# Neighbourhood attention of an encoder layer: blocks of one grid row by 64 columns against blocks of 4 by 16 queries with strips of 32 key columns

## The edit

A block is now 4 rows by 16 columns of queries, again 64 of two heads, and takes a strip of 32 key columns in 8, 12, 12 or 8 rows: 256 or 384 keys. The meta keys' scores lie in the same bank as the others, and their share of the values is one matmul for four blocks. v is turned from copies by strip. The projections are cut into eight pieces with two banks in turn (v, then k, then q), with the turning of v between the pieces; q, k, v tiles, weights and bias have two buffers, and three blocks of the pair before stay in flight over a projection. The loops over pairs are unrolled. The bias tile is filled with a large negative number by GpSimd, and a pair's bias comes in 96 transfers of 16 partitions by 8 rows by 32 elements, 48 issued by SyncE and 48 by GpSimd; VectorE adds the column mask in twelve parts a pair.

```diff
+N_BLK = 16
+STRIP = (0, 8, 24, GRID_W - 32)
+KEY_ROW = (0, 0, 4, 8)
+KEY_ROWS = (8, 12, 12, 8)
+WINDOW = 32
+SPAN = META + 12 * WINDOW
+BIAS_AT = (0, META + 8 * WINDOW, META + 8 * WINDOW, 2 * META + 20 * WINDOW)
+BIAS_W = 3 * META + 28 * WINDOW
+LAG = 3
...
-        w = sb("w_qkv", [P, DC, 3, P])
-        bias = sb("bias", [P, DRS, GRID_W])
+        w = sb("w_qkv", [P, 2, DC, 3, P])
+        bias = sb("bias", [P, 2, 4, BIAS_W])
...
+        def bias_parts(p, half):
+            for kind, r0, k0 in ((0, 0, 0), (1, 4, 0), (3, 12, 8)):
+                for qr in range(4):
+                    q = r0 + qr
+                    start = min(max(q - KR // 2, 0), ROWS - KR)
+                    at = BIAS_AT[kind] + META + (start - k0) * WINDOW
+                    for c in range(4):
+                        a = NDH * half + 16 * qr
+                        yield (bias[a:a + 16, p % 2, c, at:at + KR * WINDOW].rearrange("p (r k) -> p r k", k=WINDOW),
+                               io["bias"][p, NDH * half + 16 * c:NDH * half + 16 * c + 16, start - q + KR - 1:start - q + 2 * KR - 1,
+                                          STRIP[c]:STRIP[c] + WINDOW])
+        def bias_load(eng, p, half):
+            eng.wait_ge(bias_zero, 2)
+            if p >= 2:
+                eng.wait_ge(biased, N_BLK * (p - 1))
+            for dst, src in bias_parts(p, half):
+                eng.dma_start(dst, src).then_inc(bias_in[half][p % 2], 16)
...
+            weights(0)
+            bias_load(sp, 0, 0)
+            weights(1)
+            bias_load(sp, 1, 0)
+            for p in range(NPAIR):
+                if p + 2 < NPAIR:
+                    weights(p + 2)
+                    bias_load(sp, p + 2, 0)
+                out(p)
...
+        @block.gpsimd
+        def _(g):
+            g.memset(bias[:, :, :, :].rearrange("p k c n -> p (k c n)"), -BIG).then_inc(bias_zero, 1)
+            g.wait_ge(bias_zero, 1)
...
+            for p in range(NPAIR):
+                bias_load(g, p, 1)
...
+            def score(n):
+                p = n // N_BLK
+                r, c, w_ = cells(n)
+                pe.wait_ge(piece_in, NP * p + 7 + r // 2)
+                if n >= 2:
+                    pe.wait_ge(biased, n - 1)
+                keys = kT[:, p % 2, META:L].rearrange("p (r c) -> p r c", c=GRID_W)
+                q = qb[:, p % 2, n % N_BLK, :]
+                pe.matmul(bank[n % 2][:, 0:META], q, kT[:, p % 2, 0:META], start=True, stop=True, skip_group_check=True)
+                pe.matmul(bank[n % 2][:, META:META + w_], q, keys[:, KEY_ROW[r]:KEY_ROW[r] + KEY_ROWS[r], STRIP[c]:STRIP[c] + WINDOW],
+                          start=True, stop=True, skip_group_check=True).then_inc(scored, 1)
...
+            def values(G):
+                p, r = G // 4, G % 4
+                pe.wait_ge(pt_in, 4 * G + 4)
+                pe.wait_ge(vt_in, 5 * p + 5)
+                if G:
+                    pe.wait_ge(o_in, G)
+                pe.matmul(bank[4][:, :], vt[0:META, p % 2, 0, :], ptm[:, G % 2, :, :].rearrange("m c q -> m (c q)"), start=True, stop=False,
+                          skip_group_check=True)
+                for c in range(4):
+                    for j in range(KEY_ROWS[r] // 4):
+                        ins = pe.matmul(bank[4][:, P * c:P * c + P], vt[:, p % 2, 1 + 4 * (KEY_ROW[r] // 4 + j) + c, :],
+                                        pt[:, 4 * (G % 2) + c, P * j:P * j + P], start=False, stop=True, skip_group_check=True)
+                ins.then_inc(pv, 1)
+            for i in range(NP):
+                piece(0, i, 0)
+                piece(0, i, 1)
+                if i >= 3:
+                    turn_v(0, i - 3)
+            for n in range(NB + LAG + 2):
+                if n < NB:
+                    score(n)
+                if LAG <= n < NB + LAG:
+                    turn_p(n - LAG)
+                if n >= LAG + 4 and (n - LAG) % 4 == 0:
+                    values((n - LAG) // 4 - 1)
+                p, t = n // N_BLK + 1, n % N_BLK
+                if p < NPAIR and t == N_BLK - 1:
+                    for i in range(NP):
+                        piece(p, i, 0)
+                        piece(p, i, 1)
+                        if i >= 3:
+                            turn_v(p, i - 3)
...
+            def mask(p, c):
+                for half in range(2):
+                    v.wait_ge(bias_in[half][p % 2], 16 * N_PARTS * (p // 2) + 16 * N_PARTS)
+                for kind in (0, 1, 3):
+                    a, rows = BIAS_AT[kind] + META, KEY_ROWS[kind]
+                    part = bias[:, p % 2, c, a:a + rows * WINDOW].rearrange("p (r k) -> p r k", k=WINDOW)
+                    v.tensor_tensor(part, part, colmask[:, c, :].unsqueeze(1).to_broadcast([P, rows, WINDOW]), ALU.add).then_inc(bias_ok, 1)
...
+            for c in range(4):
+                mask(0, c)
+            for n in range(NB + LAG + 2):
+                if n < NB:
+                    scores(n)
+                if 1 <= n <= NB:
+                    norm(n - 1)
+                if n >= LAG + 4 and (n - LAG) % 4 == 0:
+                    copy_o((n - LAG) // 4 - 1)
+                p, t = n // N_BLK + 1, n % N_BLK
+                if p < NPAIR and t >= 12:
+                    mask(p, t - 12)
```

More of the change, by code:

```diff
@@ L61 @@
 _CONST = [("ident", P), ("ones", P), ("incl", 2 * P), ("sib", LEVELS * P), ("side", LEVELS * P), ("last", P),
-          ("first", P), ("before", P), ("colmask", GRID_W), ("mlow", 64), ("bit", LEVELS), ("nobit", LEVELS),
+          ("first", P), ("before", P), ("colmask", 4 * 32), ("mlow", 64), ("bit", LEVELS), ("nobit", LEVELS),
           ("eps", 8), ("blk", NBLK), ("eidx", NE), ("gidx", NG), ("iota", P), ("code", 2 * TT),
@@ L115, in constants @@
     inside = (col[None, :] >= start[:, None]) & (col[None, :] < start[:, None] + KC)
-    put("colmask", np.tile(np.where(inside, 0.0, -BIG), (2, 1)))
+    put("colmask", np.stack([np.tile(np.where(inside, 0.0, -BIG)[16 * k:16 * k + 16, STRIP[k]:STRIP[k] + 32], (8, 1))
+                             for k in range(4)], 1))
     put("eps", np.tile([LN_EPS, 4 * NORM_EPS, NORM_EPS, -0.5 * np.log(GD), 0, 0, 0, 0], (P, 1)))
@@ L448, in neighbourhood @@
         ident = con[:, C_AT["ident"][0]:C_AT["ident"][1]]
-        colmask = con[:, C_AT["colmask"][0]:C_AT["colmask"][1]]
-        WIN = KR * GRID_W
+        colmask = con[:, C_AT["colmask"][0]:C_AT["colmask"][1]].rearrange("p (c k) -> p c k", k=WINDOW)
         SCALE = NDH ** -0.5
-        first_row = [min(max(r - KR // 2, 0), ROWS - KR) for r in range(ROWS)]
-        first_bias = [first_row[r] - r + KR - 1 for r in range(ROWS)]
-        v_from = [0] + [META + P * m for m in range(TT)] + [META + GRID_W + P * m for m in range(TT - 1)]
@@ L457, in neighbourhood @@
-        v_tile = lambda row, j: 1 + row // 2 + j if row % 2 == 0 else 1 + TT + row // 2 + j
-        w = sb("w_qkv", [P, DC, 3, P])
-        bias = sb("bias", [P, DRS, GRID_W])
[L461 to L469, removed]
@@ L470, in neighbourhood @@
-        ptm = sb("probs_meta_T", [META, 2, P])
-        on = sb("o_heads", [P, SEQ])
+        THIRD = -(-L // 3)
+        thirds = [(THIRD * k, min(THIRD, L - THIRD * k)) for k in range(3)]
+        V_ROWS = ((0, 5), (5, 5), (10, 6))
+        v_thirds = [(META * (r > 0) + GRID_W * r, META * (r == 0) + GRID_W * n) for r, n in V_ROWS]
+        PIECES = [(2,) + t for t in v_thirds] + [(1,) + t for t in thirds] + [(0, META, HALF), (0, META + HALF, HALF)]
+        NP = len(PIECES)
+        w = sb("w_qkv", [P, 2, DC, 3, P])
@@ new lines, in neighbourhood @@
+        bias = sb("bias", [P, 2, 4, BIAS_W])
+        qb = sb("q_blocks", [P, 2, N_BLK, P])
+        kT = sb("kT", [P, 2, L])
+        vT = sb("vT_strips", [P, 4, ROWS, WINDOW])
+        vTm = sb("vT_meta", [P, META])
+        vt = sb("v_tiles", [P, 2, 1 + N_BLK, P])
+        s_ = sb("scores", [P, 4, SPAN])
+        nm = sb("minus_max", [P, 4])
+        sm = sb("exp_sum", [P, 4])
+        rs = sb("one_over_sum", [P, 4])
+        pt = sb("probs_T", [P, 8, 12 * WINDOW])
+        ptm = sb("probs_meta_T", [META, 2, 4, P])
@@ L472, in neighbourhood @@
+        on = sb("o_heads", [P, 2, SEQ])
         bank = [ps(f"bank{k}", [P, HALF]) for k in range(8)]
-        w_in, bias_in, bias_ok, q_zero = sem("w_qkv_in"), sem("bias_in"), sem("bias_masked"), sem("q_blocks_zero")
-        proj, qkv_in, v_turned, vt_in = sem("projected"), sem("qkv_in"), sem("v_turned"), sem("v_tiles_in")
+        w_in = [sem(f"w_qkv_in{k}") for k in range(2)]
+        bias_in, bias_ok = [[sem(f"bias{h}_in{k}") for k in range(2)] for h in range(2)], sem("bias_masked")
+        q_zero, bias_zero, proj, piece_in = sem("q_blocks_zero"), sem("bias_cleared"), sem("projected"), sem("piece_in")
@@ L476, in neighbourhood @@
+        v_turned, vt_in = sem("v_turned"), sem("v_tiles_in")
         scored, biased, maxed, exped = sem("scored"), sem("biased"), sem("maxed"), sem("exp_done")
```

(211 more changed lines are left out.)

## The program it belongs to

```python
row_start = np.clip(np.arange(rows) - kr // 2, 0, rows - kr)          # kr = 8
col_start = np.clip(col - kc // 2, 0, GRID_W - kc)                    # kc = 16
col_mask = (col[None, :] >= col_start[:, None]) & (col[None, :] < col_start[:, None] + kc)
...
s_win = jnp.einsum('bqhd,bikhd->bhqik', q_r, k_blk, preferred_element_type=jnp.float32) * scale
bias = rpb[:, dr][:, :, dc_idx].astype(jnp.float32)
s_win = jnp.where(col_mask[None, None, :, None, :], s_win + bias.transpose(0, 2, 1, 3)[None], -jnp.inf)
s_meta = jnp.einsum('bqhd,bmhd->bhqm', q_r, km, preferred_element_type=jnp.float32) * scale
s = jnp.concatenate([s_meta, s_win.reshape(B, H, GRID_W, kr * GRID_W)], axis=-1)
p = jax.nn.softmax(s, axis=-1).astype(v.dtype)
...
return (jnp.einsum('bhqm,bmhd->bqhd', p[..., :N_META], vm)
        + jnp.einsum('bhqik,bikhd->bqhd', p_win, v_blk))
```

## Where the time went without the edit

| | before |
|---|---|
| median of 3 runs | 2,669.83 us (2,666.18 to 2,670.89) |
| profiled execution | 2,682.64 us |
| its span | 2,680.9 us |
| TensorE busy (matmul) | 2,375.9 us, 89% |
| VectorE busy | 1,179.0 us, 44% |
| ScalarE busy | 714.0 us, 27% |
| GpSimd busy | 656.9 us, 25% |
| mean granted TensorE clock | 0.951 |

### Profiler output for the unedited kernel

How to read it: one execution, slowest core, us unless ns; L and a number is a source line. 1 busy time by engine, 2 the same in 40 slices (tenths; PEclk the granted TensorE clock), 3 DMA queues, 4 the chain that set the end, 5 groups by cost and what they waited for, 6 DMA issues and landing times. The chain is left out here.

```text
span 2680.9 us, 27161 instructions
## 1 busy us (share of the span) xinstructions
PE 2375.9 (89%) x9468; PEld 1442.9 (54%) x9468; DVE 1179.0 (44%) x2317; ACT 714.0 (27%) x1718; POOL 656.9 (25%) x616
## 2 busy tenths in 40 slices
PE   4599999888899999999998773999999988999987
PEld 3255655555666666666666651444444454444443
DVE  4341532548777676767776741001212251211115
ACT  4131331433343444444444331000000001111110
POOL 0000000005454555454454620001111211231210
PEclk9799999999899999999999876999999989999999
DMA  4001000011101010111110004323022426888844
GB/s 178 32 24 39 15 23 15 8 59 36 40 24 48 24 48 25 48 36 40 33 48 24 23 18 184 108 72 114 16 67 87 164 95 242 336 330 312 316 187 192
DMA packets 67591, 249.87 MB, mean 93 GB/s; under 512 B 12144, under 2 KB 28848, under 8 KB 53904
## 3 DMA queue, kind: packets, MB, share of 16 engines
q1 hardware_dynamic: 57088, 231.49, 24.0%
q0 software_dynamic: 10384, 16.84, 1.7%
HBM read 230.36 MB, written 36.80 MB: 100 GB/s over the span
## 5 line engine op out<-in xcount | busy, mean ns | idle before, releaser
L823 PE MATMUL gdn_bank<-hT,gdn_w_head 128*128 128x347 f32 (+2 forms) x1408 | 497.3, 499 | 13.8 <-DMA gdn_w_head<-in_w_gdn 10.0
L823 PEld LDWEIGHTS gdn_bank<-hT,gdn_w_head 128*128 128x128 f32 x1408 | 268.0, 199 | 172.9 <-issue 66.2
L2088 PE MATMUL tail_bank<-tail_arena 128*128 128x512 f32 x544 | 243.5, 601 | 2.2 <-DVE tail_arena L1824 1.2
L1938 PE MATMUL tail_bank<-hT,tail_arena 128*128 128x512 f32 x512 | 223.8, 595 | 0.0
L1396 POOL TENSOR_TENSOR gdn_inverse_T_side<-gdn_inverse_T,con 128x512 f32<-128x512 f32 x96 | 158.9, 1658 | 258.4 <-DVE gdn_inverse_T L1282 197.3
L518 PE MATMUL na_bank<-hT,na_w_qkv 128*128 128x512 f32 x384 | 183.6, 617 | 15.5 <-DMA na_w_qkv<-in_w_na 13.6
L1387 POOL TENSOR_TENSOR gdn_M_level_T<-gdn_M_T,con 128x512 f32<-128x512 f32 x112 | 160.2, 1432 | 133.9 <-DVE gdn_M_T L1251 105.4
L2088 PEld LDWEIGHTS tail_bank<-tail_arena 128*128 128x128 f32 x544 | 102.3, 193 | 119.8 <-issue 119.8
L1938 PEld LDWEIGHTS tail_bank<-hT,tail_arena 128*128 128x128 f32 x512 | 97.5, 191 | 120.9 <-issue 120.9
L1681 DVE SCALAR_TENSOR_TENSOR tail_arena<-tail_arena,tail_bank 128x512 f32<-128x512 f32 x32 | 20.6, 684 | 298.4 <-PE tail_bank L1956 298.4
L1444 POOL COPY gdn_meta_k_v<-gdn_k_q 128x16 f32<-128x16 f32 x16 | 3.1, 224 | 575.5 <-DVE gdn_k_q L1189 575.5
(11 more groups left out here) (348 smaller groups left out, 3968.0 us busy)
## 6 DMA issues: line engine op xcount, KB each, us to landing
tail_arena<-in_w_gate_up SPq DMA_DIRECT2D x34, 2048.0 KB, 7.8
tail_arena<-in_w_down SPq DMA_DIRECT2D x34, 1024.0 KB, 11.1
gdn_w_head<-in_w_gdn SPq DMA_DIRECT2D x32, 512.0 KB, 3.9
tail_arena<-in_w_merge SPq DMA_DIRECT2D x16, 1024.0 KB, 5.1
tail_arena<-in_w_merge SPq DMA_DIRECT2D x16, 768.0 KB, 4.5
gdn_decay_rows<-s_rows SPq DMA_DIRECT2D x8, 1024.0 KB, 5.1
gdn_decay_tiles<-s_rows SPq DMA_DIRECT2D x128, 64.0 KB, 3.4
tail_arena<-s_y SPq DMA_DIRECT2D x8, 1024.0 KB, 11.8
```

Of the source, the lines that this page charges most:

```text
L823: ins = pe.matmul(abank(n)[:, 0:hi - lo], w[:, ld % 2, c, :], hT[:, c, lo:hi], start=(c == 0), stop=(c == DC - 1))
L1938: ins = pe.matmul(bank[q][:, :], w_gate[:, DC * q + c, :], hT[:, c, META + HALF * k:META + HALF * k + HALF], start=(c == 0), stop=(c == DC ...
L2088: ins = pe.matmul(bank[2 + b % 2][:, :], xT[:, b % 2, c, :], w_up[b % RING][:, c, :], start=(c == 0), stop=(c == DC - 1))
```

## Measured

The kernel now needs 2.4% less time.

The changed kernel takes 2,604.35 us (median of 4 runs, 2,602.87 to 2,607.05), the kernel before beside it 2,669.32 us: a ratio of 0.9759, 95% interval 0.9742 to 0.9776, 65 us less.

What follows compares the result with a forecast made beforehand. TensorE was taken to bound the attention stage: four pairs at 80 us for 106 save about 100 us, less a 5 us tail and a 15 us first bias wait, net about 80 us. Forecast 2,590 us, range 2,560 to 2,640.

Steps and rivals of the forecast that it cites:

- TensorE bounds the stage: Attention stage: TensorE sets its 424 us, in four pairs of about 106 us.
- the projection with v's turning: Projection of each pair: eight chunks at 41.5 us, with the V transposes fitted in between, 44 us in all.
- the blocks' work: Sixteen blocks a pair on TensorE, at a mean of 320 keys for 512: 33 us a pair.
- The block sum: One block: scores 0.54+0.14, transposes 0.47, values 0.9, about 2.05 us; with mask waiting, 36 us a pair.
- VectorE's adding of the column masks: Last four blocks of each pair: twelve masks give some 3 us of waiting back.
- the first pair wait 15 us for its bias transfers: Stage start: GpSimd's 48 transfers end near 165 to 170 us, projections at 152, a 15 us wait.
- GpSimd's issue: Bias transfers: GpSimd issues one in about 1.0 us, against 0.43 us on SyncE.
- the last tail: After the four pairs of the stage: a tail of 5 us, taken off the saving of about 100 us.
- The way to a slower kernel: Bias transfers costing over twice the forecast: every pair waits, above 110 us, kernel about 2,700 us; chance of slower 0.05.

## Review

### Why the direction and the size were right, and why the gain stopped 14 us short

**The main cause.** The attention stage was bound by TensorE, and the change takes away TensorE work: its time at full clock in the stage falls from 391.6 to 308.6 us, 83 us. Most of that is key columns. A block has a mean of 320 keys in place of 512. With the first and last row group's blocks put up from 256 to 384 keys, all else left, the work grew by 18.9 us, 0.59 us for 128 columns in each of 32 blocks; 192 columns in 64 blocks at that price are 0.59 x 1.5 x 64 = 57 of the 83 us, an estimate. The remaining 26 were not isolated by a run. The traces show where they lie. From the start of a projection to the first scores of that pair it took 48.6 us before (215.30 to 263.94) and 43.6 after (194.13 to 237.72), 5 us in each pair; 1.6 of them were idle time, waits for v's turning, and 3.4 were work, as the separate 16-column meta matmuls went, so some 14 us in four pairs. And the meta keys' values, one matmul for each block before, are one for four blocks. Before, they were busy for 30.7 us:

```profile
L553 PE MATMUL na_bank<-na_probs_meta_T,na_v_tiles 16*128 16x128 f32 x128 | 30.7, 319 | 2.9 <-DVE na_o_heads L617 2.6
```

In one matmul for four blocks they are busy for 18.4 us where the clock holds, 12 us less. What the gain is not: with the pipeline emptied before each projection and refilled behind it, as before, the kernel took only 6.6 us more.

**TensorE bounds the stage, and its work can be priced from the trace of before: right.** The forecast put the projection with v's turning at 44 us (measured 43.6) and the blocks' work at 33 us a pair. Pair two's blocks took 45.5 us (237.72 to 283.19), of which 6.4 were idle and 5.1 lost to the clock: 34 us of work.

**The block sum left out waits and clock: this step failed.** The forecast allowed 36 us a pair for the blocks, with 3 for VectorE's adding of the column masks as the only wait, and measured were 41 to 45 us in the first three pairs and 50 in the last, with the tail. With shorter blocks, VectorE comes nearer to TensorE (28.5 us busy in a pair's blocks against 34 of TensorE's work, where 39.5 stood against 51.0 before, v's turning left out), and the sum of either engine alone is not the time of two that take turns. TensorE makes four blocks' scores and transposes, then multiplies four blocks' values in one burst while VectorE waits for its end. Before each burst it waits for the copy of the fourth block's probabilities: the copy stands on ScalarE behind an exponential that waits for VectorE. These waits are 16.1 us of the stage; the longest, 1.8 us, stand at the end of the pairs, where VectorE has the masks to add as well. At ten of the sixteen bursts the granted clock drops from 1.00 to 0.50, three times for about 7 us on end; 24.3 us are lost in the stage, against 3.7 before. So the ledger of the 65.6 us is: 83.0 of work won, 3.2 of idle time won, 20.6 given back to the clock.

**What showed it.** With the same burst moved one turn of the loop later, so that the copy is done when it comes, the kernel took 2,569.8 us, 34.6 less; the waits ahead of the burst fell to 0.7 us and the loss to the clock to 6.0. So the burst as such does not slow the clock; with the wait that stood ahead of it, most of the falls went. The Trainium skill ("TensorE: Matmul & The Clock Gate", section "A second HAM failure mode: psum-queue depth-cycling") describes, for a bf16 kernel, TensorE idling briefly between groups of matmuls often enough that the clock goes back and forth between its two levels; the trace agrees, with waits of 0.7 to 1.8 us ahead of bursts at 0.50. What stays open is which waits do it. In the changed kernel itself two bursts of one pair stand behind the same wait of 0.90 us, one at full and one at half clock. With 384 keys in every block the waits ahead of the bursts were 18.6 us, more than the 16.1, and the clock fell at three bursts only, a loss of 12.4 us. The kernel before idled as much in sum (28.3 us) and lost only 3.7 us to the clock, and where a pair's pipeline filled it idled more than half of a window at 1.00:

```profile
270.00:272.00 2.00, 0.82 (x6) 0.52 (x6) 1.93 (x6) 1.46 (x4) 0.00 (x0) 1.00 0.00 0
```

So neither the amount of waiting nor the length of one wait tells when the clock falls, and no run here separates one wait from another.

**The forecast had the first pair wait 15 us for its bias transfers: wrong, by the size of a term.** GpSimd's issue was taken as about 1.0 us from two other transfers; it measured 0.53 us, and 48 of them, behind a fill of the bias tile of 6.4 us, ended before the projection did. The first masks began at 140 us, the first scores at 153, and TensorE never waited for bias. The two misses partly cancel: the blocks of the four pairs with the last tail were forecast at 36 x 4 + 5 = 149 us and took 182, 33 us more, and the bias took 15 us less. The projections came to 176 us, as forecast. That leaves 18 us; the forecast's own terms add up to 84 us saved, which it took as about 80, and so 2,604 us stand against 2,590. That it came so near is in part luck.

**The way to a slower kernel**, every pair waiting for its bias at over 110 us a pair, needed an issue or short runs over twice as dear as forecast; the issue was half as dear, and the 384 transfers were all issued by 304 us of a stage that ends at 466.

### What to carry to other kernels

Where an engine bounds a stage, price the work that comes off it from its trace, but check how near the second engine of the loop comes once the first is shorter: here the time was then set by how the two take turns, and a copy queued behind another engine's wait cost twice, once as a wait and once in the clock. When a clock column falls in stretches of full activity, look at what stands ahead of them: moving the consumer by one turn of the loop won 35 us here, beside the 65 of the change itself. Spreading a burst also fills the gaps, but cuts matmuls into shorter ones, which cost 13.5 us of work here.

### What was not expected of the hardware

- The clock fell to 0.50 in a stage where TensorE was busy 333.5 of 358 us and, once its first weights were there, never waited longer than 1.8 us; 4 us at 0.57 came after a wait of 0.68 us, and a burst at 1.00 after a wait of 0.90 us.
- With more work the clock held better: with 384 keys in each block the loss to it was 12.4 us for 24.3, so 18.9 us of added work cost 8.9 us of stage.
- A direct transfer of 128 runs of 128 bytes kept GpSimd 0.53 us (median of 192), less than the 0.80 and 1.24 us of the two other direct transfers that it issued in the kernel before.
